# A hybrid decoder trunk: the adaLN sums as one full fp32 matmul, and bias rows made by ScalarE in two buffers

**Trace summary.** How to read it: one execution, slowest core, us unless ns; L and a number is a source line. 1 busy time by engine, 2 the same in 40 slices (tenths; PEclk the granted TensorE clock), 3 DMA queues, 4 the chain that set the end, 5 groups by cost and what they waited for, 6 DMA issues and landing times.

```text
span 1398.0 us, 18383 instructions
## 1 busy us (share of the span) xinstructions
PE 1305.6 (93%) x5861; PEld 1038.4 (74%) x5861; DVE 1150.0 (82%) x1408; ACT 846.4 (61%) x1199; POOL 119.2 (9%) x109
## 2 busy tenths in 40 slices
PE   5788879999979879999999999999999999999995
PEld 2566658888867667788788788788788788788884
DVE  3997688888558876898998998998997998998986
ACT  2344544444435453776777777777677776776774
POOL 3223021211013302000000000000000000000000
PEclk8997999999999998999999999999999999999998
DMA  9994446989627623699999999999999999999960
GB/s 300 387 386 163 148 161 238 313 296 340 240 87 264 225 91 136 216 365 335 324 366 332 325 364 335 324 348 331 345 334 338 351 333 338 350 332 326 366 217 30
DMA packets 275083, 398.41 MB, mean 285 GB/s; under 512 B 6356, under 2 KB 209116, under 8 KB 275044
## 3 DMA queue, kind: packets, MB, share of 16 engines
q1 hardware_dynamic: 273732, 393.82, 82.4%
q0 software_dynamic: 1312, 4.11, 1.0%
HBM read 396.85 MB, written 1.05 MB: 285 GB/s over the span
## 4 chain that ended last, share of the span: by engine, by line
PE 75%; DVE 15%; issue 3%; ACT 2%; SPq 1%; DMA 1%; POOL 1%; DVEq 0%; POOLq 0%; ACTq 0%
PE bank L1471 22%; PE bank L1472 22%; PE bank L1473 22%; DVE ada_acc L1079 5%; DVE w_lo L1025 4%; PE bank L1772 2%; DVE more_lo L1025 1%; PE bank L1824 1%; DMA raw<-in_w_ada 1%; SPq L513 1%; DVE h_tok L1104 1%; PE bank L1506 1%; ACT w_hi L709 1%; PE bank L1786 1%; PE bank L1601 1%
## 5 line engine op out<-in xcount | busy, mean ns | idle before, releaser
L1025 DVE TENSOR_TENSOR w_lo<-raw,w_hi 128x1024 fp32r<-128x1024 f32 x386 | 478.3, 1244 | 78.1 <-ACT w_hi L709 75.8
L709 ACT ACTIVATE w_hi<-raw 128x1024 fp32r<-128x1024 f32 x386 | 403.3, 1054 | 110.4 <-PE bank L1473 106.1
L1025 DVE TENSOR_TENSOR more_lo<-raw,more_hi 128x1024 fp32r<-128x1024 f32 x264 | 308.2, 1217 | 0.0
L709 ACT ACTIVATE more_hi<-raw 128x1024 fp32r<-128x1024 f32 x264 | 260.0, 1049 | 0.0
L1471 PE MATMUL bank<-w_hi,hT_hi 128*128 128x512 f32 x400 | 163.7, 409 | 29.4 <-DVE w_lo L1025 26.0
L1472 PE MATMUL bank<-w_hi,hT_lo 128*128 128x512 f32 x400 | 159.6, 399 | 0.0
L1473 PE MATMUL bank<-w_lo,hT_hi 128*128 128x512 f32 x400 | 159.4, 399 | 0.0
L1471 PE MATMUL bank<-more_hi,hgT_hi 128*128 128x512 f32 x368 | 153.1, 416 | 1.9 <-DVE more_lo L1025 1.9
L1472 PE MATMUL bank<-more_hi,hgT_lo 128*128 128x512 f32 x368 | 146.3, 397 | 0.0
L1473 PE MATMUL bank<-more_lo,hgT_hi 128*128 128x512 f32 x368 | 146.0, 397 | 0.0
L1079 DVE SCALAR_TENSOR_TENSOR ada_acc<-raw,silu_c,ada_acc 128x512 f32<-128x512 f32 x152 | 124.0, 816 | 14.1 <-DMA raw<-in_w_ada 7.6
(11 more groups left out here) (238 smaller groups left out, 1987.1 us busy)
## 6 DMA issues: line engine op xcount, KB each, us to landing
raw<-in_moe_w_gate SPq DMA_DIRECT2D x88, 1024.0 KB, 6.0
raw<-in_moe_w_up SPq DMA_DIRECT2D x88, 1024.0 KB, 8.4
raw<-in_moe_w_down SPq DMA_DIRECT2D x88, 1024.0 KB, 5.5
raw<-in_w_ada SPq DMA_DIRECT2D x48, 1024.0 KB, 10.8
raw<-in_w_in SPq DMA_DIRECT2D x20, 1024.0 KB, 12.6
raw<-in_ffn_w_gate SPq DMA_DIRECT2D x11, 1024.0 KB, 5.5
raw<-in_ffn_w_up SPq DMA_DIRECT2D x11, 1024.0 KB, 8.1
raw<-in_ffn_w_down SPq DMA_DIRECT2D x11, 1024.0 KB, 11.0
```

The costliest lines, as they stand in the source:

```text
L709: act.activation(like(hi_of(s)), src, ACT.Copy).then_inc(hi_done, 1)
L1025: dve.tensor_tensor(like(lo_of(s)), src, like(hi_of(s).bitcast(F32)), ALU.subtract).then_inc(split_done, 1)
```

**Timings so far.**

| what | before |
|---|---|
| time, median of 3 runs | 1393.28 us (1392.99 to 1395.87) |
| span of the profiled execution | 1398.0 us |
| TensorE busy | 1305.6 us, 93% |
| VectorE busy | 1150.0 us, 82% |
| ScalarE busy | 846.4 us, 61% |
| Pool busy | 119.2 us, 9% |
| chain that ended last, by engine | PE 75%, DVE 15%, issue 3%, ACT 2%, POOL 1% |

**Task.**

```python
D_MODEL, SEQ, DEPTH, N_MOD = 1024, 256, 2, 6
def reference(x, c, w_ada, b_ada, ...):
    sc = jax.nn.silu(c)
    for l in range(DEPTH):
        mod = sc @ w_ada[l] + b_ada[l]              # (1, 6 * 1024)
        sh1, sc1, g1, sh2, sc2, g2 = [m[:, None, :] for m in jnp.split(mod, N_MOD, axis=-1)]
        h = rmsnorm(x, norm1_g[l]) * (1.0 + sc1) + sh1
        z = h @ w_in[l]                             # 1024 x 2560
        ...                                         # gMLP gating and differential attention
        x = x + g1 * (jnp.concatenate([out_a, out_b], axis=-1) @ w_out[l])
        h = rmsnorm(x, norm2_g[l]) * (1.0 + sc2) + sh2
        f = swiglu(h, ...) if l % 2 == 0 else moe_swiglu(h, ...)   # width 2816; 8 experts, top 2
        x = x + g2 * f
    return rmsnorm(x, final_g)
```

**Patch.** For the twenty later blocks the split of the accumulator is gone: TensorE sums `ada_acc` by one matmul in full fp32, as for the first four. ScalarE makes the bias rows in place of Pool, two blocks ahead, in two buffers. VectorE waits for the sum's matmul before it begins to overwrite an accumulator, where it waited for Pool's subtraction. The memory that this frees stays unused, so that what lies behind keeps its place.

```diff
--- before.py
+++ after.py
@@ -167,10 +167,9 @@
         at_ada = at[0]
-        ada_bias = sb("ada_bias", [P, CB])
-        ada_lo = sb("ada_lo", [P, CB], F32R)
+        ada_bias = sb("ada_bias", [P, 2, CB])
         ada_acc = sb("ada_acc", [P, 2, CB])
-        ada_hi = sb("ada_hi", [P, CB], F32R)
+        at[0] += CB * 4
         at_rows = at[0]
@@ -335,8 +334,6 @@
         silu_b_done = sem("silu_b_done")
-        ada_hi_done = sem("ada_hi_done")
-        ada_split = sem("ada_split")
         consts = sem("consts")
@@ -574,25 +571,6 @@
 
-            def bias(first, last):
-
-                for i in range(first, last):
-                    layer, j = ADA[i]
-                    row = MOD_BLOCKS * layer + j
-                    if i:
-                        pool.wait_ge(bias_used, i)
-                    pool.tensor_scalar(ada_bias[:, :], b_rows[:, :], ident[:, row:row + 1], 0.0, ALU.mult, ALU.add)\
-                        .then_inc(bias_in, 1)
-
-            def modulate(first, last):
-
-                for i in range(first, last):
-                    if i + 1 < len(ADA):
-                        bias(i + 1, i + 2)
-                    pool.wait_ge(ada_hi_done, i - 3)
-                    pool.tensor_tensor(ada_lo[:, :], ada_acc[:, i % 2, :], ada_hi[:, :].bitcast(F32), ALU.subtract)\
-                        .then_inc(ada_split, 1)
-
             def shift_h(i, dst, piece, quarters=(0, 2)):
@@ -641,40 +619,25 @@
             pool.wait_ge(consts, 6)
-            pool.wait_ge(rows_in, 16)
-            bias(0, 1)
             for i, name in enumerate(("lam_q1", "lam_k1", "lam_q2", "lam_k2")):
...
             pool.dma_start(w_route[:, :, :], t["w_router"][0].rearrange("(k p) e -> p k e", p=P)).then_inc(route_in, 16)
-            bias(1, 4)
-            shift_h(0, h_tok, SH1, (0,))
-            bias(4, 5)
-            shift_h(0, h_tok, SH1, (2,))
+            shift_h(0, h_tok, SH1)
             load_gain(1)
             load_vgain(0)
-            modulate(4, 6)
             v_squares(0)
-            modulate(6, 8)
             v_scaled(0)
-            modulate(8, 10)
             add_to_x(0, BY_HALF, y_scaled)
...
             load_gain(2)
-            modulate(10, 14)
-
             load_mixer(1)
-            modulate(14, 18)
             load_gain(3)
-            modulate(18, 19)
             add_to_x(1, BY_TILE, y_scaled)
...
             load_vgain(1)
-            modulate(19, 20)
             v_squares(1)
-            modulate(20, 22)
             v_scaled(1)
-            modulate(22, 24)
             add_to_x(2, BY_HALF, y_scaled)
@@ -755,20 +718,32 @@
 
-            def modulation_hi():
+            def bias(i):
+
+                layer, j = ADA[i]
+                row = MOD_BLOCKS * layer + j
+                if i >= 2:
+                    act.wait_ge(bias_used, i - 1)
+                act.activation(ada_bias[:, i % 2, :], b_rows[:, :], ACT.Copy, scale=ident[:, row:row + 1])\
+                   .then_inc(bias_in, 1)
+
+            def modulation_next():
 
...
                 ada_no[0] += 1
-                act.wait_ge(split_done, taken(WHERE[("ada", *ADA[i], 1)], 1))
                 modulation_out(i)
-                act.wait_ge(ada_mm, i)
-                act.activation(ada_hi[:, :], ada_acc[:, i % 2, :], ACT.Copy).then_inc(ada_hi_done, 1)
+                if i + 2 < len(ADA):
+                    bias(i + 2)
 
...
 
+            act.wait_ge(consts, 6)
+            act.wait_ge(rows_in, 16)
+            bias(0)
+            bias(1)
             act.wait_ge(c_mm, 1)
@@ -793,7 +768,10 @@
                 if layer == 0:
+                    for i in range(2, 5):
+                        bias(i)
                     transposed_hi(hT_hi, 0, 0)
+                    bias(5)
 
@@ -812,14 +790,14 @@
                             if BESIDE_IN[layer][j - 1]:
-                                modulation_hi()
+                                modulation_next()
                             z_block(j - 1)
...
                             then(act.activation(scratch[:, :], eps_col[:, :], ACT.Exp))
-                modulation_hi()
+                modulation_next()
 
@@ -1066,10 +1044,8 @@
                 if half == 0 and tiles[0] == start:
-                    if 2 <= i < 6:
+                    if i >= 2:
                         dve.wait_ge(ada_mm, i - 1)
-                    if i >= 6:
-                        dve.wait_ge(ada_split, i - 5)
                     dve.wait_ge(bias_in, i + 1)
@@ -1078,7 +1054,7 @@
                         out=acc, in0=raw[:, n % RING, CB * q:CB * q + CB], scalar=silu_c[:, k:k + 1],
-                        in1=ada_bias[:, :] if first else acc, op0=ALU.mult, op1=ALU.add)
+                        in1=ada_bias[:, i % 2, :] if first else acc, op0=ALU.mult, op1=ALU.add)
 
@@ -1494,10 +1470,10 @@
                 layer, j = ADA[i]
-                pe.wait_ge(ada_split, i - 3)
+                pe.wait_ge(split_done, taken(WHERE[("ada", layer, j, 1)], 1))
                 pe.wait_ge(ada_out, i)
-                pe.matmul(bank[7][:, :], ones_r[:, :], ada_hi[:, :], start=True, stop=False)
-                pe.matmul(bank[7][:, :], ones_r[:, :], ada_lo[:, :], start=False, stop=True).then_inc(ada_mm, 1)
+                pe.matmul(bank[7][:, :], ones_r[:, :].bitcast(F32), ada_acc[:, i % 2, :], start=True, stop=True)\
+                  .then_inc(ada_mm, 1)
```

**Effect.** Change in run time: -0.43%.

| what | before | after |
|---|---|---|
| time, median of 5 runs | 1393.28 us (1392.97 to 1395.87) | 1389.11 us (1385.76 to 1389.86) |
| ratio to before, 95% interval | | 0.9957 (0.9937 to 0.9976) |
| the same in a second set (29 and 12 runs) | 1395.19 us | 1389.93 us, ratio 0.9955 (0.9940 to 0.9970) |
| span of the profiled execution | 1398.0 us | 1388.1 us |
| TensorE, VectorE, ScalarE, Pool busy | 1305.6, 1150.0, 846.4, 119.2 us | 1303.6, 1134.7, 851.9, 58.0 us |

A forecast was written before the change was run, and what follows sets the result against it. VectorE was taken to bound the input projections narrowly, TensorE the feed-forward. Gains of 9.5 us less 6.5 us of added TensorE time gave 3 us net: 1390.3 us, within 1385 to 1395.5.

The forecast's parts named there:

- the gains: Input projections, their ends and output projections: 5.5 us, 3 us and 1 us, together 9.5 us.
- inside the projections: Input projections: of some 18 us VectorE relief over nine sums, 5.5 us comes out.
- at their ends: End of each input projection: without copy and subtraction, 1.5 us saved twice, 3 us.
- the cost: All twenty later sums: added TensorE time of about 6.5 us, 3.6 us plus some 2.9 us.
- half or less of VectorE's relief comes out: Input projections: little can come out, TensorE idling only 7.6 and 3.7 us; half of it counted, 5.5 us.
- Two Pool operations in each sum cost VectorE 2 us: Input projections: Pool's two operations per sum cost VectorE an estimated 2 us, some 18 us over nine sums.
- The dearer matmul: Each of 20 sums: full fp32 matmul about 0.86 us against 0.46 for a pair, costing 0.4 us more.
- The other eleven sums: Sums not beside the feed-forward: some 2.9 us cost, part of theirs falling into idle time.
- The output projections may give 1 us: Output projections: a possible gain of 1 us.
- The way to slower: Projections bound by TensorE and accumulator release, only 3 us gained, all 8 us matmul cost: 1398 us; slower 0.16.

The follow-up runs named there:

- second traces: Kernel before and the change, each run again with no edit: medians 1397.29 us (ratio 1.000) and 1389.93 us (ratio 0.9955); spans 1394.4 and 1388.1 us.

**Why the prediction was right in sign and size, and which steps missed.**

The forecast was 1390.3 us, 3.0 us less than before; measured were 1389.1 us, 4.2 us less (ratio 0.9957, 0.9937 to 0.9976). That the traces give the kernel's own terms as 3.0 us too is partly luck: the gains were put at 9.5 us and came to some 7.0 (inside the projections 4.7 and not 5.5, at their ends 2.3 and not 3, at the output projections 0 and not 1), the cost was put at 6.5 us and came to some 4.8, and 0.7 us at the start stood in no term.

**The main cause** is the split of the old sum, a copy on ScalarE and a subtraction on Pool behind it, and of the two mainly the subtraction. Taking the split away and summing by the full matmul, with Pool still making the bias rows, cut the two input projections by 5.6 us of the whole change's 6.7 (the kernel took 1392.3 us, ratio 0.9978). Two costs went with it.

- At each projection's end TensorE no longer waits for the subtraction. From the second-last sum to the first scores it was 6.52 and 6.37 us before and is 5.35 and 5.29 us now: 2.3 us together, 1.9 if the second is taken from the other trace of before, where its end had full clock (6.02 us). The forecast had 3 us; it left out that the keys' copy comes next (waits of 0.67 and 0.61 us).
- Inside the projections the subtraction lay on VectorE's work. In one block of projection 1 it lengthened the weight subtraction `w_lo` from 1.23 to 2.18 us, and TensorE waited 1.54 us for it; in three others it lengthened an accumulation from 0.75 to some 1.7 us. With the subtraction and its copy put back as work whose result nobody reads, the projections lost 3.3 us again (the kernel took 1394.4 us, ratio 0.9992); with only ScalarE's waits put back, 0.3 us, and nothing where the clock was full. With the subtraction but no copy, which moved it 1.1 us ahead, projection 2 lost 1.35 us of the 1.77, and projection 1 from its first to its third sum 0.4 us of 1.23. The copy alone was not run, but in the block shown ScalarE had made VectorE's input before it began that copy.

That VectorE and Pool delay each other was read rightly, and so was that half or less of VectorE's relief comes out, TensorE being right behind: VectorE was busy 11.6 us less in the two projections, and some 4.7 us of that came out inside them. The Trainium skill says why in "SBUF — State Buffer", section "Who interferes with whom": a VectorE instruction with two inputs in SBUF contends with a Pool instruction that reads SBUF, and the second to start is held for the whole of it, while one with a single SBUF input, outside the two-port modes, is not. The traces agree: `w_lo` and the accumulations have two, and grew from 1.23 to 2.18 us and from 0.74 to 1.67 us beside Pool; the product that masks the spatial weights, with one input in PSUM, took 1.29 us for its pair beside a dead subtraction and 1.29 us without one.

**"Two Pool operations in each sum cost VectorE 2 us"**, some 18 us over the nine sums of the projections, was too much, and it took both for alike. VectorE's busy time fell by 11.6 us there (from 68.60 to 61.30 us in projection 1, from 56.33 to 52.04 in projection 2), 1.3 us a sum. And with two operations per sum put back on Pool beside the change, at moments when no copy held them up, only 1.25 us came back from the first to the third sum and 0.74 us in projection 2. What such an operation costs hangs on what VectorE does at that moment, and the wait for ScalarE's copy of 0.62 us had put the subtraction beside reads with two inputs in SBUF. The bias rows' move gave 1.15 and 0.6 us in the same stretches.

**The dearer matmul.** That a sum costs 0.4 us more, and 3.6 us in the feed-forward, was exact: its block went from 17.70 to 18.10 us. The rows of the feed-forward after the change:

```profile
337.50 1.02 PE L1475 MATMUL bank<-ada_acc,ones_r 128*128 128x512 f32 x2
355.60 1.02 PE L1475 MATMUL bank<-ada_acc,ones_r 128*128 128x512 f32 x2
```

The other eleven sums were put at 2.9 us. With two fp32r matmuls in the sum's place, both of the accumulator as fp32r, its low part left out, the output projections became shorter by 0.4 us each, input projection 1 by 0.15 us from first to third sum, and input projection 2 by 0.2 us: 0.8 us for the outputs and 0.4 us more in the stretches compared, less than half of the term.

**"The output projections may give 1 us"** failed. They lost 0.4 us each (27.57 to 27.99 us), the matmul's cost and no relief: their waits on VectorE were the same, 2.90 us in the second one before (first trace) and 2.90 us after.

**Not in the sum: the start and the clock.** The first matmul of projection 1 comes 0.7 us earlier. And the forecast took TensorE's clock as given. In the second traces the attentions, which the change leaves alone, are 3.5 us shorter at a granted clock of 0.93, against 0.87 and 0.82. The kernel's own terms come to -3.0 us (-2.7 with projection 2 of before at full clock); what the medians show beyond that (4.2 us, and 5.3 us in the second set of runs) fits the clock: runs of the kernel before differ by 7 us with it. For the second attention the clock goes with the change: it took 24.2 and 25.3 us in the two traces with TensorE's wait for Pool ahead of it and 23.3 us in all eight without, so 0.9 to 2.0 us come from there. For the first attention, and for the mean over many runs, it is not shown that the change brings the better clock about.

**The way to slower** was that VectorE's relief would give nothing and that the accumulator's release would bind. The first did not hold, as told above; of the second there is nothing: no accumulation waited for the matmul of an earlier sum. The view of the accumulating line after the change names what its engine sat idle for:

```profile
its engine sat idle before it (us, times) until:
  DMA raw<-in_w_ada: 23.2, 6
  DVE mod L1030: 0.2, 1
```

**What to carry to other kernels.**

Work on Pool that reads SBUF is not free because Pool is idle: look at which VectorE instruction lies beside it and how many of that one's inputs are in SBUF, and move such work beside a PSUM read, or to ScalarE. A dearer matmul can be the cheap side of such a trade where VectorE is the bound, and is paid in full where TensorE is. Compare stretches with the same granted clock before believing a difference of a few microseconds between two traces, and look whether a TensorE wait just ahead goes with the lower clock.

**What the runs showed of the hardware.**

- A matmul of 128x512 in full fp32 takes the room of about four fp32r ones of 0.23 us: replacing a pair (0.46 us) by it lengthened a dense block by 0.40 us, so 0.87 us, 3.7 times 0.23. The Trainium skill, "FP8 and Floating Point Precision", section "TensorE Precision Notes", says that true fp32 makes four passes; the trace agrees.
- A Pool subtraction of 128x512 that starts while VectorE is already in `w_lo` or an accumulation is itself held: 1.80 to 2.36 us in projection 1, against 1.27 to 1.37 us where it starts first or beside a PSUM read (1.04 us where both its inputs are one tile).
- In both traces with a TensorE wait of 1.74 or 1.76 us ahead of the second attention its matmuls then went at half rate (granted clock 0.64 and 0.50 in its first 5 us); in the eight traces without the wait they did not (1.00).
- The mean granted clock of one unchanged kernel ranged from 0.970 to 0.980 between executions, and its time from 1392.3 to 1402.1 us.
